# x for the residual loaded in eight pieces between weight loads

**Trace summary.** How to read it: one execution, slowest core, us unless ns; L and a number is a source line. 1 busy time by engine, 2 the same in 40 slices (tenths; PEclk the granted TensorE clock), 3 DMA queues, 4 the chain that set the end, 5 groups by cost and what they waited for, 6 DMA issues and landing times.

```text
span 514.8 us, 9140 instructions; the slowest of 8 cores (513.8 to 516.0 us)
## 1 busy us (share of the span) xinstructions
PE 500.5 (97%) x3601; PEld 466.9 (91%) x3601; DVE 283.7 (55%) x552; ACT 231.8 (45%) x429; POOL 112.2 (22%) x180
## 2 busy tenths in 40 slices
PE   9999999999999999999989999999999999999993
PEld 9899999877899979577889999999999999999992
DVE  3788523962466566364866585554555544444434
ACT  5566303610134365353774466555555533433321
POOL 0011088211132333231201102333333300000000
PEclk9999999999999999999998888888888888999997
DMA  7588510820051626151309886998545555555502
GB/s 187 209 253 221 174 42 12 185 73 14 7 109 38 185 54 198 39 137 19 115 10 310 224 206 158 233 243 258 164 162 173 164 163 164 169 193 174 190 14 84
DMA packets 28427, 73.72 MB, mean 143 GB/s; under 512 B 11021, under 2 KB 13663, under 8 KB 27696
## 3 DMA queue, kind: packets, MB, share of 16 engines
q1 hardware_dynamic: 26640, 70.99, 47.8%
q0 software_dynamic: 1744, 2.15, 1.9%
HBM read 70.63 MB, written 8.68 MB: 154 GB/s over the span
## 4 chain that ended last, share of the span: by engine, by line
PE 92%; DVE 3%; DMA 2%; ACT 2%; issue 1%; DVEq 0%; SPq 0%; ACTq 0%
PE bank L823 25%; PE bank L824 25%; PE bank L825 25%; PE squares L1094 2%; PE squares L1086 2%; PE bank L1023 2%; PE bank L1058 1%; PE squares L1078 1%; PE bank L998 1%; PE bank L1034 1%; DMA raw<-in_w 1%; DMA raw<-in_xo 1%; PE bank L1136 1%; PE bank L1064 1%; PE squares L946 1%
## 5 line engine op out<-in xcount | busy, mean ns | idle before, releaser
L1480 DVE TENSOR_TENSOR w_lo<-raw,w_hi 128x1024 fp32r<-128x1024 f32 x85 | 104.0, 1225 | 78.0 <-ACT w_hi L1235 78.0
L1235 ACT CAST w_hi<-raw 128x1024 fp32r<-128x1024 f32 x85 | 88.6, 1046 | 99.5 <-PE bank L825 84.8
L823 PE MATMUL bank<-m_hi,w_hi 128*128 128x264 f32 x320 | 98.1, 307 | 0.6 <-DVE m_lo L1773 0.6
L825 PE MATMUL bank<-m_hi,w_lo 128*128 128x264 f32 x320 | 97.6, 305 | 0.0
L824 PE MATMUL bank<-m_lo,w_hi 128*128 128x264 f32 x320 | 97.6, 305 | 0.0
L823 PE MATMUL bank<-a_hi,w_hi 128*128 128x264 f32 x256 | 74.2, 290 | 0.0
L824 PE MATMUL bank<-a_lo,w_hi 128*128 128x264 f32 x256 | 74.2, 290 | 0.0
L825 PE MATMUL bank<-a_hi,w_lo 128*128 128x264 f32 x256 | 74.1, 290 | 0.0
L823 PEld LDWEIGHTS bank<-m_hi,w_hi 128*128 128x128 f32 x320 | 69.4, 217 | 1.2 <-issue 0.8
L824 PEld LDWEIGHTS bank<-m_lo,w_hi 128*128 128x128 f32 x320 | 69.4, 217 | 0.1
L825 PEld LDWEIGHTS bank<-m_hi,w_lo 128*128 128x128 f32 x320 | 69.4, 217 | 0.0
(11 more groups left out here) (237 smaller groups left out, 989.8 us busy)
## 6 DMA issues: line engine op xcount, KB each, us to landing
raw<-in_w SPq DMA_DIRECT2D x92, 512.0 KB, 4.2
out_o_a_k_s<-in_cache_a_k SPq DMA_DIRECT2D x8, 382.5 KB, 8.5
out_o_a_v_s<-in_cache_a_v SPq DMA_DIRECT2D x8, 382.5 KB, 11.5
bias_raw<-bias_source SPq DMA_DIRECT2D x24, 96.0 KB, 4.3
raw<-in_dec_k SPq DMA_DIRECT2D x1, 1920.0 KB
dec_v<-in_dec_v SPq DMA_DIRECT2D x1, 1920.0 KB, 10.5
bias_raw<-bias_source SPq DMA_DIRECT2D x12, 104.0 KB, 6.7
x<-in_xq SPq DMA_DIRECT2D x1, 1056.0 KB, 7.0
```

The source lines that it names most:

```text
L823: pe.matmul(out, w[0], x[0], start=first, stop=False)
L825: return pe.matmul(out, w[1], x[0], start=False, stop=last)
L1235: last = nc.scalar.copy(half(w_hi, unit), raw_of(unit))
L1480: last = nc.vector.tensor_tensor(half(w_lo, unit), raw_of(unit), f32(half(w_hi, unit)), ALU.subtract)
```

**Timings so far.**

- time, median of 3 runs: 517.74 us (516.87 to 518.17)
- the profiled execution's own time: 518.08 us
- its spans, of the 8 cores: 513.8 to 516.0 us
- granted TensorE clock, mean of each core: 0.934 to 0.936
- TensorE matmul busy: 500.5 us, 97% of the span
- VectorE busy: 283.7 us, 55%
- ScalarE busy: 231.8 us, 45%
- DMA: 73.72 MB, mean 143 GB/s
- the load of x: 1056 KB, issue to landing: 6.8 us, issued at 268.6 us

**Task.**

```python
def ffn_sublayer(x, g_pre, w_up_l, w_down_l, g_post):
    h = rmsnorm(x, g_pre)
    a = jax.nn.relu(jnp.einsum('btd,df->btf', h, w_up_l))
    return x + rmsnorm(jnp.einsum('btf,fd->btd', a * a, w_down_l), g_post)

mp, st_p = mixer_prompt(rmsnorm(xp, g_mix_pre[l]), w_in[l], w_out[l], conv_w[l], b_sinks[l], rel_bias)
xp = xp + rmsnorm(mp, g_mix_post[l])                          # the residual that needs x again
xp = ffn_sublayer(xp, g_mlp_pre[l], w_up[l], w_down[l], g_mlp_post[l])
```

**Patch.** x is no longer loaded whole ahead of out 4. It comes in eight pieces, one block of 128 features each (128 rows of 1056 bytes, 132 KB), each issued behind the load of one of the units out 4 to out 7 and up 0 to up 3 (and ahead of the cache copy, where there is one). VectorE waits at the same place as before, for all eight.

```diff
             sp.wait_ge(weighed, NU)
             sp.wait_ge(o_taken, NU)
-            sp.dma_start(x1[:], d["xq"].rearrange("p (k n) -> p k n", k=DB)).then_inc(x_again, 16)
             for unit in STREAM[AT["out", 4]:]:
                 load(unit)
+                piece = AT[unit] - AT["out", 4]
+                if piece < DB:
+                    sp.dma_start(x1[:, piece, :], d["xq"][:, piece * TOK:(piece + 1) * TOK]).then_inc(x_again, 16)
                 if unit[0] == "up" and unit[1] < 2 * CACHE_PIECES:
                     copy_cache("a_k" if unit[1] < CACHE_PIECES else "a_v", AW, CACHE_PIECES, unit[1] % CACHE_PIECES)
...
             split_ring(FIRST_UP + 2)
-            dve.wait_ge(x_again, 16)
+            dve.wait_ge(x_again, 16 * DB)
             dve.wait_ge(norm_ready, 1)
```

**Outcome.** Run time went up by 0.73%.

| | before | changed |
|---|---|---|
| time, median of 9 runs | 517.74 us (516.87 to 518.17) | 520.65 us (519.48 to 524.72) |
| ratio of the mean times (two of the nine runs of the change, with the clocks of the two dies apart, left out) | | 1.0073, 95% interval 1.0046 to 1.0101 |
| spans of the 8 cores in the profiled execution | 513.8 to 516.0 us | 513.9 to 518.5 us |

The account below looks back on a forecast made before the run. TensorE was taken to bound the out stage, so earlier weights gain nothing; the last piece would land at 297.4 + 2.7 - 1.3 = 298.8 us, and a 0.5 us mean delay gave 517.7 + 0.5 = 518.2 us (516.9 to 520.0).

Parts of the forecast that it names:

- TensorE bounds the out stage, and earlier weights gain nothing.: Out stage, 277.1 to 290.0 us: TensorE always busy, no product waits for a weight, so earlier out 4 to out 7 gain nothing.
- The danger is the last piece, with some 0.15 us of slack.: VectorE's residual start at 298.92 us: it needs all eight pieces, with some 0.15 us of slack before TensorE is delayed.
- A piece costs 0.67 us of the queue, by its bytes, so four cost 2.7 us.: DMA queue up to up 3: 894 KB take about 4.55 us, so 132 KB take 0.67 us and pieces 4 to 7 add 2.7 us.
- A fifth of the DMA time from 277.1 to 283.5 us was free, which takes 1.3 us off the delay.: DMA engines, 277.1 to 283.5 us: a fifth was free, 1.3 us, which takes up part of the 2.7 us added.
- The last piece lands at 298.8 us, 9.5 us after the issue of up 3.: Last piece, issued behind up 3: lands at 297.4 + 2.7 - 1.3 = 298.8 us, right when VectorE wants it.
- A mean delay of 0.5 us.: Whole kernel: a small mean delay of 0.5 us, as not all the free DMA share can be used, giving 518.2 us.
- A late piece costs time one for one.: VectorE's wait before the up stage: a piece landing after 298.9 us costs time one for one.
- The strongest way to the other side: Short pieces twice as slow by the byte, no free share used: last lands near 300.7 us, 519.7 us; slower given 0.25.

**Why the prediction was wrong.**

**The main cause.** The change put the last 132 KB of x behind up 3, the fourth weight load of the up stage, in a queue that weight loads and cache copies are filling, and in rows of 1056 bytes, which cost that queue more than their bytes: about 1.1 us for a piece, where 0.67 had been counted. The last piece landed 9.3 to 11.7 us after the issue of up 3, by core, while VectorE wants it 9.6 us after. VectorE and TensorE waited up to 2.0 us, and on the three cores with the longest waits TensorE's clock then fell from 0.81 to 0.50 of full speed (1.2 GHz), which cost 1.1 us more. On the slowest core of the profiled execution that is 1.9 + 1.1 = 3.0 us by the end of the first three up products; its span was 2.5 us longer than that of the slowest core before, and the median time rose by 2.9 us, from 517.74 to 520.65 us. Four runs show the parts. With the same eight short pieces all issued behind out 4 to out 7, by 277.4 us, no core waited and the cores took 501.9 us against 501.7 before at the same mean clock near 0.99 (505.3 with the change). With the pieces where the change has them but the cache copies begun four loads later, the last piece landed 4.3 to 5.5 us after the issue of up 3 and no core waited for it (that kernel lost its time later, to late weights in the up stage). With half of x behind up 3 in four pieces of the same short rows, the ratio to the kernel before was 1.0072 (1.0037 to 1.0108); with four pieces of the same size at the same place but rows of 4224 bytes it was 1.0008 (0.9996 to 1.0021).

**Point by point.**

- *TensorE bounds the out stage, and earlier weights gain nothing.* Right for TensorE. With all pieces behind out 4 to out 7, these loads are not behind a whole x either, and the time at equal clock is that of before within 0.2 us. But the earlier landing of out 4 also brought up 0 forward, as told below at the free DMA time.
- *The danger is the last piece, with some 0.15 us of slack.* Right: VectorE's wait for x reappears nearly whole as TensorE's wait for the first low half, 1.9 and 1.9 us on the slowest core.
- *A piece costs 0.67 us of the queue, by its bytes, so four cost 2.7 us.* This is the step that failed. In the three runs with half of x behind up 3 and nothing of it between up 0 and up 3, up 3 landed 6.3 us after its issue in the mean of 16 cores near 0.935. Against that the last of the four short pieces came 4.5 us later in the change (10.8 us, mean of 8 cores) and 4.6 us later with all four behind up 3 (10.9 us): 1.1 us for a piece, and 1.8 us more than the 2.7. The same bytes in one transfer with long rows took 2.9 us, so the price by bytes holds there; four transfers with long rows took 3.7 us. The figure of 0.67 itself came from a misread period, 3.25 us for each load with its cache copy: up 0 was issued only 2.3 us ahead of up 1, so up 0 to up 3 is 8.8 us and not three times 3.25, and the same landings (4.2 us after issue for up 0, 8.1 us for up 3) give (8.8 + 3.9) / 3 = 4.2 us for 894 KB, or 0.62 us for a piece, further off still. The Trainium skill ("DMA: Bandwidth & Descriptors", section "Why small descriptors are slow") tells of a fixed overhead of about 3 cycles for each packet, beside one cycle for 32 bytes; for the 33 cycles of a 1056-byte row that is an estimate of 9%, or 0.06 us for a piece. The runs agree on the direction; their size, 0.25 us for a piece between rows of 1056 and of 4224 bytes, decides.
- *A fifth of the DMA time from 277.1 to 283.5 us was free, which takes 1.3 us off the delay.* About right in size, by a way that the prediction did not name. The pieces that count were not yet issued then. But out 4 no longer stood behind a whole x, so up 0 went out 9.75 us ahead of up 3 and not 8.8 us (slowest cores), and the queue had up to 1.0 us more for the same loads. Up 3 with nothing of x between it and up 0 landed after 6.3 us, where before it took 7.5 us in the mean: 1.2 us. These are other executions, so the size is good to some tenths.
- *The last piece lands at 298.8 us, 9.5 us after the issue of up 3.* By the means of the cores the sum is 7.5 - 1.2 + 4.5 = 10.8 us, and not 8.1 - 1.3 + 2.7 = 9.5 us; the start of 8.1 us was that of one core. With the pieces at 4.5 us the prediction's own sum gives 300.6 us, and the slowest core had the last piece at 300.8 us.
- *A mean delay of 0.5 us.* The wrong quantity. The metric is the slowest of 8 cores, and landings of the same piece differ by 2.4 us between cores. Cores near 0.935 were slower by 1.7 us in the mean (516.2 against 514.5), the median time by 2.9 us.
- *A late piece costs time one for one.* A term was missing on the late cores: the idle time was followed by 3 us at a clock of 0.50, in which products start 0.22 us apart and not 0.135, which cost 1.1 us. The same was seen with the four short pieces behind up 3. A longer stretch of products on unused data was tried as a remedy and did not settle it, as at the higher clock the waits were longer than the stretch.
- *The strongest way to the other side, short pieces twice as slow by the byte and no free share, with the last near 300.7 us and 519.7 us.* The right kind of rival: the short pieces were slower, 1.1 against 0.67 us. That the slowest core had the last one at 300.8 us is luck, as twice the price and no free share would add up to 297.4 + 5.4 = 302.8 us. A slower kernel was given 0.25, and the rival's time lacked the clock.

What is not shown: how the 0.5 us for the number of transfers comes about, whether the length of the short rows or where they start in memory costs the 1.0 us, and what the whole kernel would take if the wait came without the fall of the clock. On the four cores near 0.99 that kept their clock through idle times of 2.5 to 2.9 us, the first three up products took no longer than without such a wait.

**What to carry to other kernels.**

Price a transfer from landings of transfers with the same rows in the same stretch of the queue: the bytes alone gave 0.67 us for a piece that took 1.1. DMA time that was free before the transfer was issued helped it here only through a load that could start earlier: up 0, by up to 1.0 us. Add every byte from the load on where the queue starts to fill, and compare the last landing with the moment of use on the latest core. A transfer that is wanted at a fixed moment goes ahead of the stretch where the queue fills, as it did before this change, and if it must be split, it is split so that the rows stay long. A wait of TensorE is priced with the clock that may follow it: here 1.9 us became 3.0.

**What was not expected of the hardware.**

- Rows of 1056 bytes against 4224, at the same place, size and number of transfers: the last of 528 KB landed 10.9 against 9.9 us after the issue of the load ahead of it.
- The granted clock fell from 0.81 to 0.50 behind idle times of TensorE of 1.7 to 2.0 us that followed 3.6 us of products on unused data; on the slowest core it stood at 0.51 from 302.9 to 306.0 us and was at 0.81 again from 308 us. On cores near 0.99 it stayed at 1.00 behind idle times of 2.5 to 2.9 us in four cases and fell to 0.50 behind 2.3 to 4.6 us in eight, so the length of the wait alone does not decide. The Trainium skill ("TensorE: Matmul & The Clock Gate", section "The HAM clock gate") names 1.2 GHz as the level after idleness; 0.50 of 2.4 GHz agrees.
- Pairs of cores, and not the whole chip or a die, had a mean clock of 0.93 to 0.94 or of about 0.99 in an execution: in one execution of the kernel before, cores 6 and 7 took 514.7 and 515.9 us at 0.935 and 0.934, and cores 4 and 5 of the same die 500.0 and 504.2 us at 0.993 and 0.991. All 32 core records of the kernel with early pieces were near 0.99, where 42 of 88 of the kernel before were, between the same runs; why is open.
